# Branch and output products of the second block as three rounded products of high and low parts

### What does this kernel compute?

```python
def hybrid_layer(x, ...):
    h = rmsnorm(x, norm_mix)
    z = h @ w_in                      # queries, keys, values, gates
    ...
    att = sliding_window_attention(q_a, k_a, v_a, att_sinks)
    hm = mlstm_chunkwise(q_m, k_m, v_m, i_pre, f_pre)
    hm = rmsnorm(hm, m_head_norm) * jax.nn.sigmoid(o_m)
    mixed = jax.nn.sigmoid(g_a) * (att @ w_att_branch) + jax.nn.sigmoid(g_m) * (hm @ w_m_branch)
    x = x + mixed @ w_out
    u = jax.nn.relu(rmsnorm(x, norm_ffn) @ w_ff1)
    return x + (u * u) @ w_ff2
```

### What does the change do?

The 16 branch and output chunks of a layer are now split too, and their products go through `product3`. The high copies are put into ScalarE's order by hand: four of them among the heads and squares, one between the absolute value and the sigmoid, one right behind the root, the others between the roundings of the right-hand sides. GpSimd's loop goes on over these 16 chunks (L2879, 51 in a row without a change of line where it was 35), and the feed-forward chunks keep their places behind it. The right-hand sides are split: the attention heads are rounded by ScalarE straight from PSUM (`att_hi`), the other heads and the merged tiles pair by pair; VectorE subtracts (`pair_low`, L2752). The output products no longer wait for all four additions but for each pair's low part (`ulo`). On ScalarE the copy of the third feed-forward chunk stands between the square root and the rounding of the normalized tiles. VectorE's two subtractions of feed-forward chunks move behind the third of the residual additions.

```diff
-    umod=16, uhi=16, ulo=16, hi=2 * NF2 + MIX2, lo=NF2, lo_g=NF2 + MIX2, vtt=1, vtc=1)
+    umod=16, uhi=24, ulo=24, hi=2 * NF2 + E_FFN, lo=NF2, lo_g=NF2 + E_FFN, vtt=1, vtc=1)
...
+    m.att_hi, m.att_lo = tiles(qr_parts[:, 0:1024], 4), tiles(xc_parts[:, 2816:3840], 4)
+    m.hm_hi, m.hm_lo = tiles(qr_parts[:, 1024:2048], 4), tiles(cmp_parts[:, 0:1024], 4)
...
-            i = E_BR + k4
-            t.wait_ge(landed[stream.slot(l, i)], landed_at(i))
+            t.wait_ge(sem["lo_g"], at("lo_g", E_BR + k4 + 1))
+            xh, xl = ((m.att_hi, m.att_lo), (m.hm_hi, m.hm_lo))[b]
             for c in range(2):
                 for k in range(4):
-                    if k4 == 4 and c == 0 and k % 2 == 0:
-                        t.wait_ge(sem["hm"], at("hm", k // 2 + 1))
-                    last = mm(ps[:, unit(k4), c * S:(c + 1) * S], chunk_tile(m, i, 4 * c + k), (m.att, m.hm)[b][:, k],
-                              start=k == 0, stop=k == 3)
+                    if q == 0 and c == 0 and k % 2 == 0:
+                        t.wait_ge(sem["ulo"], at("ulo", 8 + 2 * b + k // 2 + 1))
+                    last = product3(mm, ps[:, unit(k4), c * S:(c + 1) * S], m, E_BR + k4, 4 * c + k, xh[:, k], xl[:, k],
+                                    start=k == 0, stop=k == 3)
             last.then_inc(done, 1)
...
-        t.wait_ge(sem["outm"], at("outm", 8))
         for q in range(4):
+
+            t.wait_ge(sem["outm"], at("outm", 5 + q))
             for c in range(2):
-                i = E_OUT + 2 * q + c
-                t.wait_ge(landed[stream.slot(l, i)], landed_at(i))
+                t.wait_ge(sem["lo_g"], at("lo_g", E_OUT + 2 * q + c + 1))
                 for k in range(ND):
-                    last = mm(ps[:, unit(j), c * S:(c + 1) * S], chunk_tile(m, i, k), m.merged[:, k],
-                              start=k == 0, stop=k == ND - 1)
+                    if q == 0 and c == 0 and k % 2 == 0:
+                        t.wait_ge(sem["ulo"], at("ulo", 12 + k // 2 + 1))
+                    last = product3(mm, ps[:, unit(j), c * S:(c + 1) * S], m, E_OUT + 2 * q + c, k, m.uhi_ffn[:, k], m.ulo[:, k],
+                                    start=k == 0, stop=k == ND - 1)
                 last.then_inc(done, 1)
             j += 1
...
+            act(m.att_hi[:, 2 * g:2 * g + 2], two(ps, g), ACT.Copy).then_inc(sem["uhi"], 1)
             act(m.att[:, 2 * g:2 * g + 2], two(ps, g), ACT.Copy).then_inc(sem["oc"], 1)
...
+            if h == 1:
+                later_high(E_BR)
+            elif h == 2:
+                later_high(E_BR + 1)
+                later_high(E_BR + 2)
         square_head(3)
+        later_high(E_BR + 3)
         a.wait_ge(sem["hvar"], at("hvar", 6))
         act(m.ow[:, 0], ps[0:4, 0, 0:S], ACT.Abs).then_inc(sem["absd"], 1)
+        later_high(E_BR + 4)
         act(m.gate2[:], m.gate2[:], ACT.Sigmoid).then_inc(sem["outsg"], 1)
         a.wait_ge(sem["rows"], at("rows", 1))
         act(m.ow[:, 1], m.ow[:, 1], ACT.Sqrt, bias=m.con[0:4, CON["eps2"]:CON["eps2"] + 1]).then_inc(sem["hsd"], 1)
 
-        for i in range(E_FFN, E_FFN + HIGH):
-            a.wait_ge(landed[stream.slot(l, i)], landed_at(i))
-            high(i)
-        rms(1)
+        def pair_high(signal, k, dst, src):
+            a.wait_ge(sem[signal], at(signal, k + 1))
+            act(dst, src, ACT.Copy).then_inc(sem["uhi"], 1)
+
+        later_high(E_BR + 5)
+        for q in range(2):
+            pair_high("hm", q, m.hm_hi[:, 2 * q:2 * q + 2], m.hm[:, 2 * q:2 * q + 2])
+        later_high(E_BR + 6)
+        later_high(E_BR + 7)
+        for q in range(4):
+            pair_high("outm", 4 + q, m.uhi_ffn[:, 2 * q:2 * q + 2], m.merged[:, 2 * q:2 * q + 2])
+            if q < 2:
+                later_high(E_OUT + q)
+        for i in range(2, 8):
+            later_high(E_OUT + i)
+        for q in range(4):
+            if 1 <= q < 3:
+                later_high(E_FFN + q - 1)
+            a.wait_ge(sem["xres"], at("xres", q + 1))
+            for n in (2 * q, 2 * q + 1):
+                act(m.sq[:, n], m.h[:, n], ACT.Square).then_inc(sem["usq"], 1)
+        a.wait_ge(sem["uvar"], at("uvar", 2))
+        act(m.sd, ps[:, 0, 0:S], ACT.Sqrt, bias=con("eps2", 1)).then_inc(sem["usd"], 1)
+        later_high(E_FFN + 2)
...
+        def pair_low(k, dst, src, hi):
+            v.wait_ge(sem["uhi"], at("uhi", 8 + k + 1))
+            tt(dst, src, hi, ALU.subtract).then_inc(sem["ulo"], 1)
+
+        def att_low(g):
+            v.wait_ge(sem["oc"], at("oc", g + 1))
+            pair = slice(2 * g, 2 * g + 2)
+            pair_low(g, m.att_lo[:, pair], m.att[:, pair], m.att_hi[:, pair])
...
+            if h == 1:
+                att_low(0)
+                att_low(1)
...
+        for q in range(2):
+            pair = slice(2 * q, 2 * q + 2)
+            pair_low(2 + q, m.hm_lo[:, pair], m.hm[:, pair], m.hm_hi[:, pair])
...
+                if b == 1:
+                    pair = slice(2 * q, 2 * q + 2)
+                    pair_low(4 + q, m.ulo[:, pair], m.merged[:, pair], m.uhi_ffn[:, pair])
...
-            if q in (1, 2):
-                low(E_FFN + q - 1, q)
+            if q == 3:
+                low(E_FFN, 1)
+                low(E_FFN + 1, 2)
...
-        for i in range(MIX2):
+        for i in range(E_FFN):
```

More of the change, by code:

```diff
@@ L2353, in down @@
         def down(i, f, fk, last=False):
-            t.wait_ge(sem["lo_g"], at("lo_g", MIX2 + fk + 1))
+            t.wait_ge(sem["lo_g"], at("lo_g", E_FFN + fk + 1))
             t.wait_ge(sem["hidlo"], at("hidlo", fk + 1))
@@ L2364, in layer @@
         ends = pair_by_tiles(t, mm, m, [ps[:, 4 + c, 0:S] for c in range(2)], (E_FFN, E_FFN + 1), m.uhi_ffn, m.ulo,
-                             lambda k: t.wait_ge(sem["uhi"], at("uhi", 8 + k + 1)),
-                             lambda k: t.wait_ge(sem["ulo"], at("ulo", 8 + k + 1)))
+                             lambda k: t.wait_ge(sem["uhi"], at("uhi", 16 + k + 1)),
+                             lambda k: t.wait_ge(sem["ulo"], at("ulo", 16 + k + 1)))
         ends[0].then_inc(done, 1)
@@ L2401, in later_high, with rms @@
             high(i)
-        def rms(k):
+        def rms():
             for n in range(ND):
-                if k == 0 and l == 0:
+                if l == 0:
                     a.wait_ge(whole, DEPTH * SIGNALS1["whole"] + n + 1)
@@ L2410, in rms @@
                 if n % 2 == 0:
-                    a.wait_ge(sem["xres"], at("xres", n // 2 + 1 if k == 1 else n // 2 - 3))
+                    a.wait_ge(sem["xres"], at("xres", n // 2 - 3))
                 act(m.sq[:, n], m.h[:, n], ACT.Square).then_inc(sem["usq"], 1)
-            a.wait_ge(sem["uvar"], at("uvar", k + 1))
+            a.wait_ge(sem["uvar"], at("uvar", 1))
             act(m.sd, ps[:, 0, 0:S], ACT.Sqrt, bias=con("eps2", 1)).then_inc(sem["usd"], 1)
@@ L2420, in high_u @@
                 act(dst[:, n], m.u[:, n], ACT.Copy).then_inc(sem["uhi"], 1)
-        rms(0)
+        rms()
         high_u(0, m.uhi2)
@@ L2626, in low_u @@
         def low_u(k, n, uhi):
-            v.wait_ge(sem["uhi"], at("uhi", 8 * k + n + 1))
+            v.wait_ge(sem["uhi"], at("uhi", 16 * k + n + 1))
             tt(m.ulo[:, n], m.u[:, n], uhi[:, n], ALU.subtract).then_inc(sem["ulo"], 1)
@@ L2766, in layer @@
                 last.then_inc(sem["outm"], 1)
+                if b == 1:
+                    pair = slice(2 * q, 2 * q + 2)
+                    pair_low(4 + q, m.ulo[:, pair], m.merged[:, pair], m.uhi_ffn[:, pair])
                 j += 1
         def low(i, count):
-            v.wait_ge(sem["hi"], at("hi", MIX2 + count))
+            v.wait_ge(sem["hi"], at("hi", E_FFN + count))
             tt(low_of(m, i), chunk_of(m, i), high_of(m, i), ALU.subtract).then_inc(sem["lo"], 1)
         for q in range(4):
-            if q in (1, 2):
-                low(E_FFN + q - 1, q)
+            if q == 3:
+                low(E_FFN, 1)
+                low(E_FFN + 1, 2)
             v.wait_ge(done, done_at(E_OUT + 2 * q + 1))
@@ L2820, in low_down @@
         def low_down(i, count):
-            g.wait_ge(sem["hi"], at("hi", MIX2 + count))
+            g.wait_ge(sem["hi"], at("hi", E_FFN + count))
             nc.gpsimd.tensor_tensor(low_of(m, i), chunk_of(m, i), high_of(m, i), ALU.subtract)\
                 .then_inc(sem["lo_g"], 1)
-        for i in range(MIX2):
+        for i in range(E_FFN):
             g.wait_ge(sem["hi"], at("hi", i + 1))
```

### What did one profiled run look like?

The page is one execution under the profiler, slowest core; times in us unless marked ns, Lnnn a source line. Parts: engine busy times, 40 slices in busy tenths (PEclk is TensorE's granted clock), DMA queues, the critical chain, the costliest instruction groups (busy, mean ns, idle before and its releaser), DMA issues.

```text
span 2661.0 us, 51176 instructions
## 1 busy us (share of the span) xinstructions
PE 2570.4 (97%) x19578; PEld 2418.1 (91%) x19578; DVE 1799.2 (68%) x2822; ACT 1207.9 (45%) x2019; POOL 998.5 (38%) x588
## 2 busy tenths in 40 slices
PE   3999999999999999999999999999999999999999
PEld 3999999888889989989998878999988999988999
DVE  6775898567685686669884666765843676753676
ACT  2444446245554454444542555444642444552444
POOL 2433986200033233358860000333650244650243
PEclk9999999899999999999999999999999999999999
DMA  8775874333477677767643335775444566443564
GB/s 331 255 270 173 267 225 148 98 98 115 134 261 245 177 244 272 238 219 232 197 128 89 95 96 187 272 242 161 137 118 121 152 187 189 149 122 117 154 188 134
DMA packets 131491, 481.28 MB, mean 181 GB/s; under 512 B 14848, under 2 KB 14848, under 8 KB 130560
## 3 DMA queue, kind: packets, MB, share of 16 engines
q1 hardware_dynamic: 107280, 389.12, 47.0%
q0 software_dynamic: 23040, 83.90, 8.7%
q10 hardware_dynamic: 1008, 6.00, 0.6%
HBM read 475.82 MB, written 3.15 MB: 180 GB/s over the span
## 4 chain that ended last, share of the span: by engine, by line
PE 86%; DVE 6%; POOL 3%; ACT 3%; issue 1%; DVEq 1%; DMA 0%; SPq 0%; ACTq 0%; POOLq 0%
PE ps L451 21%; PE ps L453 21%; PE ps L452 21%; PE ps L703 4%; PE ps L2335 2%; PE ps L557 2%; PE ps L2302 2%; POOL ring_parts L1976 1%; POOL eb L2028 1%; PE ps L505 1%; PE ps L933 1%; PE ps L462 1%; PE ps L465 1%; PE ps L463 1%; DVE eb L1394 1%
## 5 line engine op out<-in xcount | busy, mean ns | idle before, releaser
L452 PE MATMUL ps<-u_parts,high 128*128 128x256 f32 x3680 | 1040.0, 283 | 0.0
L452 PEld LDWEIGHTS ps<-u_parts,high 128*128 128x128 f32 x3680 | 704.1, 191 | 0.4
L1067 ACT ACTIVATE high<-ring 128x1024 fp32r<-128x1024 f32 x461 | 485.6, 1056 | 394.0 <-PE ps L453 358.1
L451 PE MATMUL ps<-ac_parts,high 128*128 128x256 f32 x1824 | 517.8, 284 | 6.6 <-DVE ring_parts L1446 6.6
L453 PE MATMUL ps<-ac_parts,ring_parts 128*128 128x256 f32 x1824 | 516.3, 283 | 0.0
L1981 POOL TENSOR_TENSOR ring_parts<-ring,high 128x1024 fp32r<-128x1024 f32 x88 | 224.9, 2556 | 471.7 <-ACT high L1067 471.7
L451 PE MATMUL ps<-h_parts,high 128*128 128x256 f32 x1328 | 384.0, 289 | 5.0 <-POOL ring_parts L1976 4.4
L453 PE MATMUL ps<-h_parts,ring_parts 128*128 128x256 f32 x1328 | 377.2, 284 | 0.0
L1976 POOL TENSOR_TENSOR ring_parts<-ring,high 128x1024 fp32r<-128x1024 f32 x138 | 331.5, 2409 | 104.8 <-ACT high L1067 103.6
L451 PEld LDWEIGHTS ps<-ac_parts,high 128*128 128x128 f32 x1824 | 345.6, 189 | 8.5 <-DVE ring_parts L1446 8.1
L1446 DVE TENSOR_TENSOR ring_parts<-ring,high 128x1024 fp32r<-128x1024 f32 x176 | 217.8, 1239 | 197.0 <-ACT high L1067 186.2
(11 more groups left out here) (464 smaller groups left out, 5002.8 us busy)
## 6 DMA issues: line engine op xcount, KB each, us to landing
ring<-stream_dram SPq DMA_DIRECT2D x736, 512.0 KB, 3.7
xc<-ada_dram POOLq DMA_DIRECT2D x84, 512.0 KB, 5.7
z<-ada_dram POOLq DMA_DIRECT2D x36, 512.0 KB, 6.9
qr<-ada_dram POOLq DMA_DIRECT2D x36, 512.0 KB, 6.4
h_aside<-ac ACTq DMA_DIRECT2D x2, 1024.0 KB, 4.0
eb<-ada_dram POOLq DMA_DIRECT2D x4, 512.0 KB, 5.1
h<-h_aside ACTq DMA_DIRECT2D x2, 1024.0 KB, 6.1
conb<-con_dram ACTq DMA_DIRECT2D x1, 1032.0 KB, 8.8
```

The lines of the kernel that those rows point to most:

```text
L451: mm(out, hi, xh, start=start, stop=False, **kw)
L452: mm(out, hi, xl, start=False, stop=False, **kw)
L1067: act(high_of(m, i), chunk_of(m, i), ACT.Copy).then_inc(made, 1)
```

### How fast was the old version?

| | us |
|---|---|
| median of three runs | 2668.25 (2665.41 to 2671.11) |
| the profiled execution | 2662.64 |
| its span in the trace | 2661.0 |
| TensorE busy | 2570.4 (97%) |
| VectorE busy | 1799.2 (68%) |
| ScalarE busy | 1207.9 (45%) |
| GpSimd busy | 998.5 (38%) |

### Faster or slower?

| | before | changed |
|---|---|---|
| median of seven runs, us | 2667.33 (2658.81 to 2671.11) | 2676.03 (2673.91 to 2684.78) |
| profiled execution, its span, us | 2662.64, 2661.0 | 2676.03, 2674.0 |
| TensorE busy, us | 2570.4 | 2561.9 |

What follows compares the result with a forecast made beforehand. TensorE, busy 97% of the span, was taken as the bound. Despite 18.6 us less work, order changes add 3.7 us and half clock 5.1 us: +8.8 us on the 2668.25 us median, forecast 2677 us, range 2660 to 2684.

Steps and rivals of the forecast that it cites:

- The saving: Branch and output chunks: three rounded products replace one fp32 product, 0.58 us less a chunk, 18.6 us less TensorE work.
- Stretch 2: From the spread of the head factors to the end of the eighth branch; five rounded chunks, forecast 2.9 us less.
- The quicker pace: Rounded products at 0.116 us instead of 0.120; twelve chunks behind the spread would take off another 2.8 us.
- Place 1: Before the spread: ScalarE's queue behind the fifth chunk's copy and VectorE's factor held by GpSimd, spread 4.3 us later.
- Place 3: Last branch to end of output products: GpSimd holds merge additions, TensorE waits 3.4 and 2.0 us; still 1.0 us less.
- stretch 3: From the end of the eighth branch to the start of the sums of squares; 29.28 us before, 30.31 changed, first layer.
- Place 4: After the output products: GpSimd's subtraction holds the first normalized tile, 1.45 us more a layer for TensorE.
- The clock: Behind the two places with long new waits a layer: half-clock stretches of 1.7 us each, 5.1 us more in all.
- The sum: Whole kernel: places add 1.85 us a layer, 3.7 in all; with 5.1 us of half clock, 8.8 us more.
- (a): Merges and last factor: VectorE is not held by GpSimd on 128x512 tiles; faster, 2659 us; chance 0.17.
- (b): VectorE is held but TensorE's clock stays up behind the waits; 2670 to 2672 us, no measurable change; chance 0.21.
- (c): VectorE held, and the clock stays down longer or GpSimd falls behind in the branches; 2682 to 2690 us; chance 0.10.

Runs made afterwards that it cites:

- products of zeros: Changed kernel with 29 products of zeros on TensorE between the third branch chunk and the spread, filling the 6.75 us wait; 2673.69 us, one run.
- the quickest kernel: Changed kernel with first three branch chunks in fp32 again, copies reordered, merge in PSUM, third feed-forward copy early; median 2648.94 us, 0.9936 of the kernel before.
- the merge in PSUM: Changed kernel with the second branch's product and sum written back to PSUM, so VectorE reads at most one SBUF tile; 2667.35 us, one run.
- the kernel with all four costs taken away: Changed kernel, all 32 chunks rounded, with fifth, sixth and third feed-forward chunks' copies moved and the second branch's merge in PSUM; 2653.41 us, one run.

### Why was the prediction right, and where only its sum was?

- **The saving.** Right. Stretch 2 without a fall of the clock is 16.43 us (products of zeros, second layer), 3.0 us less than before, where 2.9 was forecast: in a run of five an fp32 chunk takes 17.53 / 5 = 3.51 us and a rounded one 14.52 / 5 = 2.90 us. The quicker pace, which the prediction put at 2.8 us more for twelve chunks, would by its own figures (24 chunks in two layers, 0.096 us each) be 2.3 us, and did not show.
- **Place 1.** Right, in both of its parts: +4.60 us, 4.3 forecast. One run took the queue behind the copy away (3.75 us), another the hold (1.37 us); together they are 5.1 us of the wait, and 0.5 us of it is only that the first branch chunk is through sooner. The rows from which the hold was forecast show two operations (SCALAR_TENSOR_TENSOR at 2.48 us, TENSOR_TENSOR at 0.41); 1.79 and 0.41 us are now the same instruction with and without GpSimd beside it.
- **Place 3.** Right in kind. The waits were forecast at 3.4 and 2.0 us and came to 3.33 and 1.23; without any hold the stretch takes 23.90 us, 5.4 us less than before the change, as forecast. With the work at 23.90 - 0.77 = 23.13 us and the two waits, stretch 3 would be 27.7 us, 1.6 us less than before (1.0 forecast).
- **Place 4.** Right: +1.30 us, 1.45 forecast, and gone from the stretch when the subtraction was moved away.
- **The clock.** Mis-sized: not much more than half of what it cost. The step said one stretch of half clock for each long wait, of the size of that behind the wait of 2.16 us, 1.7 us. Behind the wait of 6.75 us it cost 20.12 - 16.43 = 3.7 us, behind the two in the output chunk 30.31 - 27.7 = 2.6 us: 6.3 us a layer in place of 3.4, or 12.6 us in all. Of this some 1.6 us in each layer had been paid in the trace before the change (behind the wait of 2.16 us in the first, behind the spread in the second), so it is 9.3 us more, where 5.1 was forecast.
- **The sum.** The places make 4.60 - 3.0 - 1.6 + 1.30 = +1.3 us a layer, 2.6 in all (3.7 forecast), with the clock 12 us, and with the later start of the stretch the 13 us between the two traces. The forecast was 8.8, and between the medians lie 8.7. That 2677 lies so near to 2676 is luck: the profiled execution of before lies 4.7 us under its kernel's median and the changed one's on its median, so that the clock term, which was too small, was made good by the scatter of the runs. This scatter goes with the clock: in the eleven runs of the kernel before that stand beside the quickest kernel the spans go from 2654.0 to 2673.9 us at mean granted clocks of 0.994 to 0.987, and span times clock is 2638 to 2641 us in each; the seven runs of the changed kernel were granted 0.983 to 0.987. The sign and its reasons are shown; the last few us are not.
- **The rivals.** (a) falls by the 2.54 us and by the merge in PSUM, which is the same merge not held. (b) falls by the windows at 0.50. Of (c) the longer stay of the clock is what happened, though the time it gave for that, 2682 us and more, was not reached; GpSimd did not fall behind, as the kernel with all four costs taken away shows.

### What carries over to other kernels?

A saving on the bounding engine is worth what the next chain leaves of it: three of the eight branch chunks were made quicker ahead of a chain of ScalarE and VectorE, where TensorE could only wait longer. When work is given to GpSimd, look for the VectorE instructions beside it that read two SBUF tiles and stand on the path; write one of their inputs to PSUM, or place GpSimd's work where VectorE is not on the path. A conversion that waits for a buffer must not stand in a queue ahead of an instruction that a longer chain needs.

### What did the runs show of the hardware that was not expected?

Behind a longer wait the half clock lasts longer: 3.4 us behind a wait of 0.35 us, 3.4 us in one layer and 6.8 in the other behind 2.56 and 3.00, and 10.2 us behind 5.38 and 6.75, of which TensorE still waited for 0.5 to 3.1 us. And it comes without a wait, too: behind the spread's four-row products with no idle time at all in one layer of two, with 0.35 us in one of two layers before the change and in both in the quickest kernel. Behind the same wait of 2.16 us it came in the first layer of the kernel before and in no layer of the changed one. Over the ten traces it is there in seven of the ten layers in which TensorE had waited 0.43 us ahead of the first feed-forward product, 8 us earlier, and in one of the ten in which it had waited 1.73 us. Whether the one wait has a part in the other's fall is not shown.
